# A hybrid decoder step on one core: products of the first weight tile row by row, with the next token group's transposes, squares and scalings between them

## The chip, the core and the metric

The kernel runs on one core of a Trainium2 chip. The metric is the time of one execution in device microseconds (us). TensorE, ScalarE, VectorE, GpSimd and SyncE each work through a queue of their own in order and meet only at semaphores. In profile rows PE is TensorE's matmul, PEld its weight load, ACT ScalarE, DVE VectorE, POOL GpSimd and SP SyncE.

## What is computed

The reference is one step of a decoder layer for 1024 new prompt tokens with 16 meta tokens before them, and for 8 running sequences of 4 tokens: 1072 tokens of 1024 features, in fp32. Cut to what the change touches:

```python
xn = rmsnorm(h, norm_mix)        # h * rsqrt(mean(h*h) + 1e-6) * norm_mix
z = xn @ w_in                    # 1024 -> 3592 features
...                              # short convolutions, gated delta net, state updates
h = h + concat(y_a, y_b) @ w_out
u = relu(rmsnorm(h, norm_ffn) @ w_up)
h = h + (u * u) @ w_down         # then a last rmsnorm
```

The change lies in the first norm and in the products of `xn` with the first 128 columns of `w_in`.

## The kernel before

**Precision.** Each fp32 operand of a large product is split into a high part, rounded to the matmul's type, and a low part, the remainder. A product is three matmuls into one bank: high by high, low by high, high by low (`dense_part`, lines 1334 to 1336). One such triple for one 128-feature row `k` of one token group is called a product row here; eight of them sum into one bank.

**Token groups and tiles.** Tokens lie in nine tiles: tile 0 has the 32 sample and 16 meta tokens, tiles 1 to 8 have 128 prompt tokens each. Three groups take three tiles each: 304, 384 and 384 columns. The input comes token-major. SyncE's queue loads tiles 0, 1 and 2 alone, then the first weight tile, then tiles 3 to 5 in one DMA (line 703) and tiles 6 to 8 in another (line 704).

**The start of the kernel, by engine.** For each group in turn:

- ScalarE squares each tile and sums along the features (line 987, followed by a read of the accumulator). After group 0's squares it splits the high part of the first weight tile (`split_high(0)`). Then for each of the eight feature rows it copies the turned row from its bank to `xn_high`, scaled by the norm weight (line 995).
- VectorE makes mean and epsilon (line 1884), GpSimd raises to the power -0.5 (line 763), and VectorE scales the tile in place (line 1890). Then for each feature row VectorE makes `xn_low` from the same bank (line 1894). This is called the split here.
- TensorE turns the three tiles of the group, one feature row at a time: three transposes into one bank (line 1361). For group 0 the eight rows have eight banks. Later groups cycle through banks 3 to 7, so that a row waits until the split of the row five before it has read the bank. After the eight rows TensorE waits for the group's last split and makes its eight product rows in banks 0, 1 and 2:

```python
                if g == 0:
                    pe.wait_ge(w_low, 1)
                pe.wait_ge(x_low, KT * (g + 1))
                dense_part(0, g, normed, range(KT))
```

Rows are numbered through the groups here, m = 8 * g + k, so rows 0 to 7 are group 0, 8 to 15 group 1, 16 to 23 group 2.

**After it.** TensorE turns the rows of the convolution weights (lines 1371 and 1373), makes the small products for the gates (1381 and 1383), and goes on to the second of the 28 weight tiles. From there the order of the work around each product group is set by tables of due steps, which the change doesn't touch. Weight loads wait for the split of the tile two before.

Of the kernel before, what the change touches and what calls it, by code (L numbers as in the profile page):

```python
# [7 lines left out]
ALU = mybir.AluOpType  # L8
ACT = mybir.ActivationFunctionType
AX = mybir.AxisListType  # L10
F32 = mybir.dt.float32
F32R = mybir.dt.float32r

P = 128
D = 1024
KT = D // P
# [5 lines left out]
EPS = 1e-6  # L22
# [5 lines left out]
GROUPS = [(0, C0 + 2 * P), (C0 + 2 * P, 3 * P), (C0 + 5 * P, 3 * P)]  # L28
GTILES = [(0, 1, 2), (3, 4, 5), (6, 7, 8)]
# [28 lines left out]
def tile_cols(t):  # L58

    return (0, C0) if t == 0 else (C0 + (t - 1) * P, P)  # L60


def kept_cols(t):

    return (0, NS) if t == 0 else (NS + (t - 1) * P, P)
# [28 lines left out]
def build(nc, x_prompt, x_sample, state_conv_a, state_conv_qkv, state_ssm, meta_tokens, norm_mix, w_in,  # L94
# [4 lines left out]
    with ctx:  # L99
# [14 lines left out]
        def place(name, shape, dt, offset):  # L114
            return nc.alloc_sbuf_tensor_at(name, shape, dt, offset=offset)

        def small(name, shape):
            size = 4
            for s in shape[1:]:
                size *= s  # L120
            t = place(name, shape, F32, at["small"])
            at["small"] += (size + 31) // 32 * 32
            assert at["small"] <= 229368, name
            return t

        def sem(name):
            return ctx.enter_context(nc.semaphore(name))

        ps_pair = [ctx.enter_context(nc.psum_tensor(f"banks{i}", [P, 2, 512], F32)) for i in range(4)]
        ps = [ps_pair[i // 2][:, i % 2, :] for i in range(8)]  # L130

        xh = place("xn_high", [P, KT, TOK], F32R, R1)
        xl = place("xn_low", [P, KT, TOK], F32R, R1 + KT * SLOT)
# [22 lines left out]
        square_out = place("square_out", [P, D], F32, RK)  # L156
# [15 lines left out]
        eye, upper = cm[:, 0:P], cm[:, P:2 * P]  # L172
# [6 lines left out]
        tn = small("tn", [P, 16])  # L179
# [5 lines left out]
        ssx = small("ssx", [P, NT])  # L185
        rx = small("rx", [P, NT])
# [96 lines left out]
        def fin_bank(r):  # L283

            return 0 if r == NT - 1 else 4 + 2 * (r % 2)
# [4 lines left out]
        x_sq = sem("x_sq"); x_pow = sem("x_pow"); x_ms = sem("x_ms"); x_scaled = sem("x_scaled")  # L290
        x_turned = sem("x_turned"); x_high = sem("x_high"); x_low = sem("x_low")
# [48 lines left out]
        def in_bank(n, g):  # L340
            return ps[(3 * n + g) % 4]

        def out_bank(n, g):
            return ps[(n % 2) * 3 + g]
# [143 lines left out]
        def x_tile(t):  # L488
            return x_small[0:C0, :] if t == 0 else x_big[:, t - 1, :]

        def x_arrived(eng, t):
            if t == 0:
                eng.wait_ge(s_xin[0], 32)
            elif t <= 2:
                eng.wait_ge(s_xin[t], 16)
            else:
                eng.wait_ge(s_xin[2 + t // 3], 16)

        def turn_bank(g, k):

            m = KT * g + k
            return k if g == 0 else 3 + (m - KT) % 5

        def rows(t):
            return C0 if t == 0 else P
# [45 lines left out]
        def round_step(u):  # L551

            if u < FIRST_ROUND:
                return 0, 0
            if u < NEXT_ROUND:
                return 1, u - FIRST_ROUND + 1
            return 2 + (u - NEXT_ROUND) // STEPS, (u - NEXT_ROUND) % STEPS + 1
# [404 lines left out]
        def _(act):  # L962
# [11 lines left out]
            def split_high(n):  # L974

                act.wait_ge(w_load[n % 2], 16 * (n // 2 + 1))
                if n >= 2:
                    act.wait_ge(acc_done, 3 * (n - 1))
                act.activation(w_h[n % 2][:, :, :], w_raw[n % 2][:, :, :], ACT.Copy).then_inc(w_high, 1)  # L979

            for g, (c0, w) in enumerate(GROUPS):

                for t in GTILES[g]:
                    x_arrived(act, t)
                    if t:
                        act.wait_ge(x_sq, t)
                    act.activation(square_out[0:rows(t), :], x_tile(t), ACT.Square,
                                   accum_out=ssx[0:rows(t), t:t + 1]).then_inc(x_sq, 1)
                if g == 0:
                    split_high(0)  # L990
                    act.wait_ge(rows_kept, 1)

                for k in range(KT):
                    act.wait_ge(x_turned, KT * g + k + 1)
                    act.activation(xh[:, k, c0:c0 + w], ps[turn_bank(g, k)][:, 0:w], ACT.Copy,
                                   scale=tn[:, k:k + 1]).then_inc(x_high, 1)
            act.wait_ge(s_row, 128)
            act.activation(ab_w[:, :, 0:8], ab_raw[:, :, :], ACT.Copy).then_inc(ab_hi, 1)
            split_high(1)
# [209 lines left out]
            for n in range(N_IN):  # L1209
# [3 lines left out]
                for g in range(3):  # L1213
# [12 lines left out]
                    t, s = round_step(u)  # L1226
# [88 lines left out]
            for r, t in enumerate(FIN):  # L1315
                c = kept_cols(t)[1]
# [3 lines left out]
                for half in range(2):  # L1320
                    ins = act.activation(yt[r % NY][0:c, 512 * half:512 * half + 512], ps[fin_bank(r) + half][0:c, :],
                                         ACT.Square, accum_out=sc["sso"][0:c, t, half:half + 1])
# [4 lines left out]
        def _(pe):  # L1327
            def dense_part(n, g, rhs, ks, first=0, last=KT - 1):

                c0, w = (GROUPS if n < N_IN else KEPT_GROUPS)[g]  # L1330
                bank = in_bank(n, g) if n < N_IN else out_bank(n, g)
                for k in ks:
                    hi, lo = rhs(k)
                    pe.matmul(bank[:, 0:w], w_h[n % 2][:, k, :], hi[:, c0:c0 + w], start=(k == first), stop=False)  # L1334
                    pe.matmul(bank[:, 0:w], w_h[n % 2][:, k, :], lo[:, c0:c0 + w], start=False, stop=False)  # L1335
                    ins = pe.matmul(bank[:, 0:w], w_l[n % 2][:, k, :], hi[:, c0:c0 + w], start=False, stop=(k == last))  # L1336
                    if k == last:
                        ins.then_inc(acc_done, 1)
# [7 lines left out]
                return xh[:, k, :], xl[:, k, :]  # L1346


            for g, (c0, w) in enumerate(GROUPS):
                for k in range(KT):  # L1350
                    if g == 0 and k == 0:
                        pe.wait_ge(rows_kept, 1)
                    m = KT * g + k
                    if g:

                        pe.wait_ge(x_low, m - 4 if m >= KT + 5 else m - KT + 4)
                    for t in GTILES[g]:
                        o, c = tile_cols(t)
                        if k == 0:
                            pe.wait_ge(x_scaled, t + 1)  # L1360
                        ins = pe.transpose(ps[turn_bank(g, k)][:, o - c0:o - c0 + c], x_tile(t)[:, P * k:P * k + P],
                                           eye[0:c, 0:c])
                    ins.then_inc(x_turned, 1)
                if g == 0:
                    pe.wait_ge(w_low, 1)
                pe.wait_ge(x_low, KT * (g + 1))
                dense_part(0, g, normed, range(KT))

            pe.wait_ge(s_row, 128)
            for f in range(QKVW // P):  # L1370
                ins = pe.transpose(ps[3][:, 28 * f:28 * f + 28], rows_q[:, P * f:P * f + P], eye[0:28, 0:28])
            for f in range(CONV // P):
                ins = pe.transpose(ps[4][:, 19 * f:19 * f + 19], rows_a[:, P * f:P * f + P], eye[0:19, 0:19])
# [3 lines left out]
            for g, (c0, w) in enumerate(GROUPS):  # L1377
# [4 lines left out]
                for k in range(KT):  # L1382
                    ins = pe.matmul(ps[6 + g % 2][0:16, 0:w], ab_w[:, k, 0:16], xl[:, k, c0:c0 + w], start=False,
                                    stop=(k == KT - 1))
# [299 lines left out]
            for n in range(N_IN):  # L1684
                kind, i, _ = IN_TILES[n]
                for g in range(3):
# [24 lines left out]
                    t, s = round_step(u)  # L1711
# [159 lines left out]
        def _(dve):  # L1871
# [5 lines left out]
                ins.then_inc(dve_step, 1)  # L1877
                dve.wait_ge(dve_step, steps[0])

            for g, (c0, w) in enumerate(GROUPS):  # L1880

                for t in GTILES[g]:
                    dve.wait_ge(x_sq, t + 1)
                    dve.tensor_scalar(ssx[0:rows(t), t:t + 1], ssx[0:rows(t), t:t + 1], 1.0 / D, EPS, ALU.mult,
                                      ALU.add).then_inc(x_ms, 1)
                    if t == 0:
                        dve.wait_ge(rows_turned, 1)
                        dve.tensor_copy(tn[:, :], ps[0][:, 0:16]).then_inc(rows_kept, 1)
                    dve.wait_ge(x_pow, t + 1)
                    dve.tensor_scalar(x_tile(t), x_tile(t), rx[0:rows(t), t:t + 1], None, ALU.mult).then_inc(x_scaled, 1)  # L1890

                for k in range(KT):
                    dve.wait_ge(x_high, KT * g + k + 1)
                    dve.scalar_tensor_tensor(out=xl[:, k, c0:c0 + w], in0=ps[turn_bank(g, k)][:, 0:w], scalar=tn[:, k:k + 1],  # L1894
                                             in1=xh[:, k, c0:c0 + w].bitcast(F32), op0=ALU.mult,
                                             op1=ALU.subtract).then_inc(x_low, 1)
            dve.wait_ge(rows_turned, 2)
            dve.tensor_copy(tq[:, :, :], ps[3][:, 0:336].rearrange("p (f r) -> p f r", r=28)).then_inc(rows_kept, 1)
            dve.tensor_copy(ta[:, :, :], ps[4][:, 0:76].rearrange("p (f r) -> p f r", r=19)).then_inc(rows_kept, 1)
# [429 lines left out]
            for n in range(N_IN):  # L2329
                kind, i, _ = IN_TILES[n]  # L2330
                for g in range(3):
# [30 lines left out]
                    t, s = round_step(u)  # L2362
# [183 lines left out]
```

## Time and profile before

| | |
|---|---|
| median of three runs | 1381.41 us (1381.25, 1381.41, 1383.57) |
| the profiled execution | 1384.54 us, of it the span of the trace 1382.7 us |
| TensorE busy | 1338.4 us, 97% of the span |
| VectorE, GpSimd, ScalarE busy | 60%, 39%, 30% |
| mean granted clock of TensorE | 0.988 |

A timeline row gives start and duration in us, engine, line, operation, output and inputs, and in brackets how long the engine stood idle before and what ended that. Durations of matmuls overlap, since they are pipelined: the pace is read from one start to the next. A row of a table of stretches gives the stretch, its length, the busy time of each engine with the number of instructions, the granted TensorE clock as a share of full speed, the DMA share and the GB/s moved. All durations come from the profiled execution.

### The profile page before, as it was taken

How to read it: one execution, taken by the hardware profiler on the slowest of the kernel's cores; microseconds unless marked ns; L12 is line 12 of the kernel's file. 1: busy time of each engine (PE TensorE's matmuls, PEld its weight loads, DVE VectorE, ACT ScalarE, POOL GpSimd, SP SyncE). 2: the span in 40 equal slices, each digit the busy share in tenths (PEclk: the TensorE clock that was granted, in tenths of full speed). 3: DMA queues.
4: the chain of work that ended last, by engine and by line, in shares of the span. 5: the costliest groups of instructions: out<-in, count | busy, mean ns of one | idle time of the engine just before them, and what ended most of it. 6: DMA issues, size and time to landing. Idle time of an engine off the chain costs nothing.

```text
span 1382.7 us, 22591 instructions
## 1 busy us (share of the span) xinstructions
PE 1338.4 (97%) x9089; PEld 1304.8 (94%) x9089; DVE 826.5 (60%) x1376; ACT 414.3 (30%) x812; POOL 536.0 (39%) x550
## 2 busy tenths in 40 slices
PE   5999999899999999999999999999999999999997
PEld 4899999789999999998999999999999999999997
DVE  4356679623545445545675675656756567566855
ACT  5376642212212122322122232222322223222412
POOL 2223112301111121121246657466574565745811
PEclk9999999999999999999999999999999999999999
DMA  6022455543222222222111211112111111120203
GB/s 185 23 77 71 124 148 156 122 133 111 77 77 71 83 70 67 66 63 77 46 46 31 62 47 47 47 45 63 34 59 47 41 53 47 47 62 32 77 36 121
DMA packets 161850, 99.88 MB, mean 72 GB/s; under 512 B 19639, under 2 KB 156371, under 8 KB 161746
## 3 DMA queue, kind: packets, MB, share of 16 engines
q1 hardware_dynamic: 137216, 85.31, 21.2%
q10 hardware_dynamic: 24530, 13.13, 3.5%
q8 instruction: 72, 1.18, 0.3%
q14 instruction: 32, 0.26, 0.1%
HBM read 77.62 MB, written 20.80 MB: 71 GB/s over the span
## 4 chain that ended last, share of the span: by engine, by line
PE 85%; DVE 8%; ACT 2%; issue 2%; DMA 1%; POOL 1%; SPq 1%; ACTq 0%; DVEq 0%; POOLq 0%
PE banks L1805 9%; PE banks L1807 9%; PE banks L1806 9%; PE banks L1334 8%; PE banks L1336 8%; PE banks L1335 8%; PE banks L1822 7%; PE banks L1823 7%; PE banks L1821 7%; DVE inverse L2114 2%; DVE outer L2112 2%; PE banks L1837 1%; PE banks L1502 1%; PE banks L1838 1%; PE banks L1839 1%
## 5 line engine op out<-in xcount | busy, mean ns | idle before, releaser
L1805 PE MATMUL banks<-hg_high,w_high 128*128 128x384 f32 (+1 forms) x768 | 250.1, 326 | 0.5 <-POOL w_low L903 0.5
L1807 PE MATMUL banks<-hg_high,w_low 128*128 128x384 f32 (+1 forms) x768 | 247.8, 323 | 0.0
L1806 PE MATMUL banks<-hg_low,w_high 128*128 128x384 f32 (+1 forms) x768 | 247.6, 322 | 0.0
L2449 DVE TENSOR_TENSOR hT<-hT,banks 128x528 f32<-128x528 f32 x280 | 189.4, 701 | 84.4 <-PE banks L1823 76.2
L1334 PE MATMUL banks<-xn_high,w_high 128*128 128x384 f32 (+1 forms) x672 | 228.8, 341 | 5.4 <-DVE xn_low L1894 5.4
L1335 PE MATMUL banks<-xn_low,w_high 128*128 128x384 f32 (+1 forms) x672 | 221.7, 330 | 0.0
L1336 PE MATMUL banks<-xn_high,w_low 128*128 128x384 f32 (+1 forms) x672 | 221.6, 330 | 0.0
L771 POOL TENSOR_TENSOR w_low<-w_raw,w_high 128x1024 fp32r<-128x1024 f32 x37 | 90.9, 2457 | 272.1 <-ACT w_high L979 272.1
L1805 PEld LDWEIGHTS banks<-hg_high,w_high 128*128 128x128 f32 x768 | 144.5, 188 | 2.6 <-POOL w_low L903 2.3
L1806 PEld LDWEIGHTS banks<-hg_low,w_high 128*128 128x128 f32 x768 | 144.6, 188 | 0.3 <-issue 0.3
L1807 PEld LDWEIGHTS banks<-hg_high,w_low 128*128 128x128 f32 x768 | 144.4, 188 | 0.0
L1334 PEld LDWEIGHTS banks<-xn_high,w_high 128*128 128x128 f32 x672 | 129.7, 193 | 7.7 <-DVE xn_low L1894 4.6
L922 POOL TENSOR_TENSOR w_low<-w_pair,w_high 128x256 fp32r<-128x256 f32 x140 | 104.2, 762 | 67.0 <-ACT w_high L1289 67.0
L1335 PEld LDWEIGHTS banks<-xn_low,w_high 128*128 128x128 f32 x672 | 129.8, 193 | 0.0
L1336 PEld LDWEIGHTS banks<-xn_high,w_low 128*128 128x128 f32 x672 | 129.3, 192 | 0.0
L903 POOL TENSOR_TENSOR w_low<-w_raw,w_high 128x1024 fp32r<-128x1024 f32 x31 | 79.1, 2552 | 129.3 <-ACT w_high L1271 129.3
L2428 DVE TENSOR_TENSOR u_row<-banks,h_squares 128x384 f32<-128x384 f32 (+1 forms) x96 | 50.1, 522 | 131.8 <-PE banks L1807 131.5
L1823 PE MATMUL banks<-op_high_T,w_low 128*128 128x264 f32 x448 | 127.7, 285 | 0.0
L1822 PE MATMUL banks<-op_low_T,w_high 128*128 128x264 f32 x448 | 127.7, 285 | 0.0
L1821 PE MATMUL banks<-op_high_T,w_high 128*128 128x264 f32 x448 | 127.1, 284 | 0.0
L1289 ACT ACTIVATE w_high<-w_pair 128x256 fp32r<-128x256 f32 x140 | 55.5, 415 | 177.9 <-PE banks L1807 84.7
L1823 PE MATMUL banks<-op_high_B,w_low 128*128 128x264 f32 x336 | 95.8, 285 | 0.0
(316 smaller groups left out, 2804.7 us busy)
## 6 DMA issues: line engine op xcount, KB each, us to landing
w_raw<-in_w_up SPq DMA_DIRECT2D x32, 512.0 KB, 4.1
w_pair<-in_w_down SPq DMA_DIRECT2D x32, 512.0 KB, 3.4
w_raw<-in_w_in SPq DMA_DIRECT2D x28, 512.0 KB, 4.3
w_raw<-in_w_out SPq DMA_DIRECT2D x8, 512.0 KB, 4.1
x_slice<-in_x_prompt SPq DMA_DIRECT2D x8, 512.0 KB, 4.4
out<-y_tok SPq DMA_DIRECT2D x8, 512.0 KB, 2.6
x_tok<-in_x_prompt SPq DMA_DIRECT2D x2, 1536.0 KB, 14.1
v_kept_rows<-v_feat SPq DMA_DIRECT2D x4, 536.0 KB, 3.1
```

Of the source, the lines that this page charges most:

```text
L771: pool.tensor_tensor(w_l[n % 2][:, :, :], w_raw[n % 2][:, :, :], w_h[n % 2][:, :, :].bitcast(F32), ALU.subtract).then_inc(w_low, 1)
L922: pool.tensor_tensor(set_of(w_l, b, s), set_source(n, PRODUCTS[x][0]), set_of(w_h, b, s).bitcast(F32), ALU.subtract).then_inc(w_low, 1)
L1334: pe.matmul(bank[:, 0:w], w_h[n % 2][:, k, :], hi[:, c0:c0 + w], start=(k == first), stop=False)
L1335: pe.matmul(bank[:, 0:w], w_h[n % 2][:, k, :], lo[:, c0:c0 + w], start=False, stop=False)
L1336: ins = pe.matmul(bank[:, 0:w], w_l[n % 2][:, k, :], hi[:, c0:c0 + w], start=False, stop=(k == last))
L1805: pe.matmul(bank[:, 0:w], w_h[half][:, k, :], hg_h[:, k, c0:c0 + w], start=(k == 0), stop=False)
L1806: pe.matmul(bank[:, 0:w], w_h[half][:, k, :], hg_l[:, k, c0:c0 + w], start=False, stop=False)
L1807: ins = pe.matmul(bank[:, 0:w], w_l[half][:, k, :], hg_h[:, k, c0:c0 + w], start=False, stop=(k == KT - 1))
L1821: pe.matmul(bank, high[:, j, :], op_h[name][:, j, cols], start=(j == 0), stop=False)
L1822: pe.matmul(bank, high[:, j, :], op_l[name][:, j, cols], start=False, stop=False)
L1823: ins = pe.matmul(bank, low[:, j, :], op_h[name][:, j, cols], start=False, stop=(j == FB // 2 - 1))
L2449: dve.tensor_tensor(hc, hc, both, ALU.add if sign > 0 else ALU.subtract).then_inc(acc_read_dve, 1)
```

## The change

Two tables and a number set where group 1's and group 2's work is put, by row:

```diff
+        SQUARE_AFTER = {2: 3, 4: 4, 5: 5, 7: 6, 8: 7, 9: 8}
+        SCALE_AFTER = {5: 3, 6: 4, 7: 5, 9: 6, 10: 7, 11: 8}
+        TURN_AHEAD = 5
```

ScalarE squares group 0's tiles and splits the weight as before; then it goes through the 24 rows, and squares tile 3 after row 2, tile 4 after row 4, and so on:

```diff
+            for t in GTILES[0]:
+                square_x(t)
+            split_high(0)
+            act.wait_ge(rows_kept, 1)
+            for m in range(3 * KT):
...
+                act.wait_ge(x_turned, m + 1)
+                act.activation(xh[:, k, c0:c0 + w], ps[turn_bank(g, k)][:, 0:w], ACT.Copy,
+                               scale=tn[:, k:k + 1]).then_inc(x_high, 1)
+                if m in SQUARE_AFTER:
+                    square_x(SQUARE_AFTER[m])
```

TensorE turns group 0 whole, then makes one product row at a time, each as soon as its own split is there, and after product row m it turns row m + 5. `turn_x` holds the same waits and transposes as before; the first row of a group still needs all three of its tiles scaled:

```diff
-                pe.wait_ge(x_low, KT * (g + 1))
-                dense_part(0, g, normed, range(KT))
...
+            for k in range(KT):
+                turn_x(k)
+            pe.wait_ge(w_low, 1)
+            for m in range(3 * KT):
+                pe.wait_ge(x_low, m + 1)
+                dense_part(0, m // KT, normed, [m % KT])
+                if KT <= m + TURN_AHEAD < 3 * KT:
+                    turn_x(m + TURN_AHEAD)
```

VectorE puts the mean of a tile one row ahead of its scaling, both between splits:

```diff
+            for m in range(3 * KT):
...
+                dve.wait_ge(x_high, m + 1)
+                dve.scalar_tensor_tensor(out=xl[:, k, c0:c0 + w], in0=ps[turn_bank(g, k)][:, 0:w], scalar=tn[:, k:k + 1],
+                                         in1=xh[:, k, c0:c0 + w].bitcast(F32), op0=ALU.mult,
+                                         op1=ALU.subtract).then_inc(x_low, 1)
+                if m + 1 in SCALE_AFTER:
+                    mean_x(SCALE_AFTER[m + 1])
+                if m in SCALE_AFTER:
+                    scale_x(SCALE_AFTER[m])
```

GpSimd's and SyncE's instructions are the same, in the same order.

## Rows read from the trace of the kernel before

**Rows 1.** Page, busy time, share of the span and instructions of each engine.
```profile
PE 1338.4 (97%) x9089; PEld 1304.8 (94%) x9089; DVE 826.5 (60%) x1376; ACT 414.3 (30%) x812; POOL 536.0 (39%) x550
```
**Rows 2.** Page, the chain that ended last, by engine.
```profile
PE 85%; DVE 8%; ACT 2%; issue 2%; DMA 1%; POOL 1%; SPq 1%; ACTq 0%; DVEq 0%; POOLq 0%
```
**Rows 3.** Waits of TensorE, 13 to 50 us: total, times, longest.
```profile
PE banks L1334 <- DVE xn_low L1894: 5.4, 3, 2.1
```
**Rows 4.** Stretches of the start: length, busy times, PEclk, DMA share, GB/s.
```profile
core 0: us, PE busy (x) PEld busy (x) DVE busy (x) ACT busy (x) POOL busy (x), PEclk, DMA share, GB/s
13.37:20.05 6.68, 6.68 (x22) 3.43 (x22) 3.50 (x7) 3.60 (x7) 2.15 (x1) 1.00 1.06 379
20.05:21.31 1.26, 0.00 (x0) 0.03 (x1) 0.76 (x2) 1.23 (x2) 0.00 (x0) 1.00 1.20 291
...
27.04:30.80 3.76, 3.40 (x26) 2.49 (x24) 2.62 (x5) 3.23 (x7) 0.00 (x0) 1.00 0.00 0
30.80:32.53 1.73, 0.00 (x1) 0.01 (x1) 1.68 (x5) 1.69 (x4) 0.00 (x0) 1.00 0.00 0
32.53:38.38 5.85, 5.85 (x25) 5.81 (x26) 2.52 (x6) 2.30 (x4) 1.66 (x3) 0.71 0.02 4
...
43.86:49.62 5.76, 5.76 (x24) 5.51 (x25) 0.00 (x0) 0.01 (x1) 0.00 (x0) 0.74 0.00 0
49.62:58.39 8.77, 8.77 (x65) 5.54 (x64) 0.65 (x2) 0.90 (x2) 2.74 (x5) 1.00 0.23 62
```
**Rows 5.** Timeline of TensorE, starts of products over 304 and 384 columns.
```profile
22.21 0.46 PE L1334 MATMUL banks<-xn_high,w_high 128*128 128x304 f32 x1
22.46 0.46 PE L1335 MATMUL banks<-xn_low,w_high 128*128 128x304 f32 x1
...
26.62 0.30 PE L1334 MATMUL banks<-xn_high,w_high 128*128 128x304 f32 x1
26.76 0.30 PE L1335 MATMUL banks<-xn_low,w_high 128*128 128x304 f32 x1
...
36.81 0.34 PE L1334 MATMUL banks<-xn_high,w_high 128*128 128x384 f32 x1
36.98 0.34 PE L1335 MATMUL banks<-xn_low,w_high 128*128 128x384 f32 x1
```
**Rows 6.** Timeline of ScalarE, one row and two squares.
```profile
15.65 0.52 ACT L995 ACTIVATE xn_high<-banks,tn 128x304 fp32r<-128x304 f32 x1 [0.37 <-PE banks L1361]
...
20.50 1.05 ACT L987 ACTIVATE square_out<-x_tok 128x1024 f32<-128x1024 f32 x1
...
21.73 1.06 ACT L987 ACTIVATE square_out<-x_tok 128x1024 f32<-128x1024 f32 x1
```
**Rows 7.** Issue of line 703's DMA (tiles 3 to 5), and its landing.
```profile
3.05 0.58 SPq L703 DMA_DIRECT2D x_tok<-in_x_prompt  x1
...
DMA to landing us min/median/max: 12.5/12.5/12.5
```
**Rows 8.** Timeline of VectorE, a split, a mean and a scaling.
```profile
16.20 0.53 DVE L1894 SCALAR_TENSOR_TENSOR xn_low<-banks,tn,xn_high 128x304 fp32r<-128x304 f32 x1 [0.35 <-ACT xn_high L995]
...
21.67 0.15 DVE L1884 TENSOR_SCALAR ssx<-ssx 128x1 f32<-128x1 f32 x1 [0.50 <-ACT square_out L987]
22.49 0.75 DVE L1890 TENSOR_SCALAR x_tok<-x_tok,rx 128x1024 f32<-128x1024 f32 x1 [0.66 <-POOL rx L763]
```
**Rows 9.** Timeline of TensorE's weight loads, fifteen transposes of group 1.
```profile
26.90 1.70 PEld L1361 LDWEIGHTS banks<-c_main,x_tok 128*128 128x128 f32 x15
```
**Rows 10.** Timeline of TensorE near the end, first products behind a row of transposes.
```profile
1359.01 0.38 PE L1837 MATMUL banks<-u_last_high,w_last_high 128*128 128x288 f32 x1
1359.23 0.29 PE L1838 MATMUL banks<-u_last_low,w_last_high 128*128 128x288 f32 x1
1359.36 0.30 PE L1839 MATMUL banks<-u_last_high,w_last_low 128*128 128x288 f32 x1
```
**Rows 11.** Stretches near the end: products with transposes between, then transposes alone.
```profile
1358.22:1370.40 12.18, 12.18 (x98) 12.14 (x96) 6.04 (x16) 3.80 (x12) 1.65 (x3) 1.00 0.30 120
1370.40:1374.67 4.27, 3.18 (x26) 2.42 (x24) 2.06 (x5) 2.26 (x7) 0.54 (x1) 1.00 0.32 129
```

More of the change, by code:

```diff
@@ L979, in split_high, with square_x @@
                 act.activation(w_h[n % 2][:, :, :], w_raw[n % 2][:, :, :], ACT.Copy).then_inc(w_high, 1)
[L981 to L996, printed above, removed]
+            def square_x(t):
+                x_arrived(act, t)
+                if t:
+                    act.wait_ge(x_sq, t)
+                act.activation(square_out[0:rows(t), :], x_tile(t), ACT.Square,
+                               accum_out=ssx[0:rows(t), t:t + 1]).then_inc(x_sq, 1)
+            for t in GTILES[0]:
[3 more added lines that the diff above has]
+            for m in range(3 * KT):
+                g, k = m // KT, m % KT
+                c0, w = GROUPS[g]
+                act.wait_ge(x_turned, m + 1)
[3 more added lines that the diff above has]
+                    square_x(SQUARE_AFTER[m])
             act.wait_ge(s_row, 128)
@@ L1346, in normed, with turn_x @@
                 return xh[:, k, :], xl[:, k, :]
[L1349 to L1365, printed above, removed]
-                pe.wait_ge(x_low, KT * (g + 1))
-                dense_part(0, g, normed, range(KT))
+            def turn_x(m):
+                g, k = m // KT, m % KT
+                c0 = GROUPS[g][0]
+                if m == 0:
+                    pe.wait_ge(rows_kept, 1)
+                if g:
+                    pe.wait_ge(x_low, m - 4 if m >= KT + 5 else m - KT + 4)
+                for t in GTILES[g]:
+                    o, c = tile_cols(t)
+                    if k == 0:
+                        pe.wait_ge(x_scaled, t + 1)
+                    ins = pe.transpose(ps[turn_bank(g, k)][:, o - c0:o - c0 + c], x_tile(t)[:, P * k:P * k + P],
+                                       eye[0:c, 0:c])
+                ins.then_inc(x_turned, 1)
+            for k in range(KT):
[6 more added lines that the diff above has]
+                    turn_x(m + TURN_AHEAD)
             pe.wait_ge(s_row, 128)
@@ L1878, in link, with mean_x @@
                 dve.wait_ge(dve_step, steps[0])
[L1880 to L1896, printed above, removed]
+            def mean_x(t):
+                dve.wait_ge(x_sq, t + 1)
+                dve.tensor_scalar(ssx[0:rows(t), t:t + 1], ssx[0:rows(t), t:t + 1], 1.0 / D, EPS, ALU.mult,
+                                  ALU.add).then_inc(x_ms, 1)
@@ new lines, in scale_x @@
+            def scale_x(t):
+                dve.wait_ge(x_pow, t + 1)
+                dve.tensor_scalar(x_tile(t), x_tile(t), rx[0:rows(t), t:t + 1], None, ALU.mult).then_inc(x_scaled, 1)
+            for t in GTILES[0]:
+                mean_x(t)
+                if t == 0:
+                    dve.wait_ge(rows_turned, 1)
+                    dve.tensor_copy(tn[:, :], ps[0][:, 0:16]).then_inc(rows_kept, 1)
+                scale_x(t)
+            for m in range(3 * KT):
+                g, k = m // KT, m % KT
+                c0, w = GROUPS[g]
+                dve.wait_ge(x_high, m + 1)
[6 more added lines that the diff above has]
+                    scale_x(SCALE_AFTER[m])
```

## The prediction

> **What bounds the kernel now.** I read the page first, then the waits of TensorE, then stretches of the start, then single starts. On the page TensorE is busy for 97% of the span [rows 1], and it carries 85% of the chain that ended last [rows 2]. So time is won only where TensorE stands still or runs slowly. The change touches the stretch from 13.4 to 49.6 us. The reader is to see two losses there.
>
> The first is standing still. The first products of each of the three token groups wait for the vector engine's last split row, 5.4 us in three waits [rows 3]. Two of them are the stretches without PE work, 20.05 to 21.31 and 30.80 to 32.53 [rows 4].
>
> The second is the clock. A product over 304 columns starts 0.25 us after the one before it at 22.21, and 0.14 us after it at 26.62 [rows 5]: these are 1.2 and 2.4 GHz. The clock column reads 1.00 in the first stretches although the pace is slow, so up to 26.62 us the spacing has to be read instead. After that the column shows 0.71 and 0.74 in the second and third group of products, that is 2 x (1 - 0.71) x 5.85 = 3.4 us and 2 x (1 - 0.74) x 5.76 = 3.0 us of them at half pace, and 1.00 in the transposes of group 1 [rows 4]. The fall in the second group came after a pause of 1.73 us [rows 4], and in the first group the clock rose only after 5 us of products (21.31 to 26.62).
>
> **The change, step by step.** It adds no arithmetic and no DMA: 72 transposes, 72 products, nine squares and nine scalings stay. The order on three engines changes, and each is an in-order queue.
>
> *ScalarE.* Square 3 now stands behind row 2, square 4 behind row 4, square 5 behind row 5. A row takes 0.52 us, a square with its read 1.23 (from 20.50 to 21.73) [rows 6]. Row 2 starts at 15.65 as before, because the transposes of group 0 wait for neither. The DMA of tiles 3 to 5 was issued at 3.05 and landed 12.5 us later, at 15.6 [rows 7], so square 3 doesn't wait. Then: square 3 to 17.40, rows 3 and 4 to 18.44, square 4 to 19.67, row 5 to 20.19, square 5 to 21.42, row 6 to 21.94, row 7 to 22.46. Row 7, for whose split all products of group 0 used to wait, is itself late now.
>
> *VectorE.* A split starts 0.55 us after its row and takes 0.53; a mean takes 0.15; the scaling starts 0.82 after the mean (GpSimd's power lies between) and takes 0.75 [rows 8]. Split 6 runs 21.97 to 22.50, mean 5 to 22.65, scaling 4 to 23.40, split 7 to 23.93, scaling 5 to 24.68. Power 5 is ready at 22.50 + 0.82 = 23.32 and costs nothing. GpSimd and SyncE keep their orders.
>
> *TensorE up to there.* Products 0 to 3 no longer wait for split 7. They start at 20.05 instead of 21.31, and 12 x 0.25 = 3.0 us later, at 23.1, the row of transposes 8 is next. It needs tiles 3 to 5 scaled, and product row 4 is queued behind it. So a new wait stands here, 23.1 to 24.7: 1.6 us in place of the 1.26 at 20.05, with four product rows already done.
>
> *TensorE from 24.7 on.* Sixteen pairs (transposes of row m+5, products of row m) and four last product rows. At the high clock a transpose takes 1.70/15 = 0.113 us, a row 0.34 [rows 9]. Products take 3 x 0.14 = 0.42 or 3 x 0.17 = 0.52 [rows 5]. Changing from transposes to products costs once 0.22 - 0.13 = 0.09 us (1359.01 to 1359.23, against 1359.23 to 1359.36), read near the end of the kernel, where both alternate already [rows 10]. Sum: 4 x 0.85 + 12 x 0.95 + 4 x 0.52 = 16.9 us, so 41.6.
>
> *What could be late inside it.* With row 8 at 25.2, the three squares and three scalings of group 2 end at 31.97 by the same durations. Transposes 16 are due at 24.7 + 4 x 0.85 + 4 x 0.95 = 31.9, so 0.1 us of waiting. Splits 8 to 11 are ready before their products. The waits for the last split and the slow bank-bound rows of transposes (3.40 us busy in 3.76 [rows 4]) are then covered by products. The end is 41.7 instead of 49.6, **7.9 us sooner**, if the clock is high from 24.7 on.
>
> *The clock.* Nothing in this trace shows three transposes and three products in turn at the low clock, so its cost needs bounds. Lower end 0: products 0 to 3 have raised it. Upper end of this case: it is low for another 3.4 us, as long as the slow stretch of the second group, and half of that, 1.7 us, is lost. I take the middle, 0.85: the nearest rows are the three groups of products, each of which raised the clock after 3 to 5 us. Saving: 7.9 - 0.85 = **7.0 us**. A clock that stays low is a rival below.
>
> *Afterwards.* TensorE is busy for all of 49.62 to 58.39 [rows 4]. All that follows (the projection's copies, the next weight's split, the loads that wait for it) hangs on semaphores of this stage, so it moves along whole.
>
> **The sum.** The profiled execution took 1384.54 us around a span of 1382.7; 7.0 less is 1377.5. It stands 3.1 above the median of the runs shown, 1381.41 (they spread over 2.3). I carry the saving to the median: **1374.4 us**.
>
> **Rivals.** *1. The clock stays low (slower).* Place: the sixteen pairs. Mechanism: transposes don't raise the clock, and now no product row stands without them. For it: 22 transposes on end, 13.37 to 20.05 (0.30 us each), did not raise it, and products at once followed at 0.25 [rows 4, 5]. Against it: once high, the clock was kept at 1.00 by rows of transposes between products (1358 to 1370) and even by a stretch of transposes alone (1370 to 1375) [rows 11]. Transposes therefore count for something. In a low pair of 1.87 us products still fill 0.96. Price: a transposing row takes 0.91, product rows 0.76 or 0.96 (0.25 x 384/304 a product), the switch 0.15 (0.09 at the high clock, at most twice that). 4 x 1.8 + 12 x 2.0 + 4 x 0.96 is 35.0, so the end is 59.7, **10 us later: 1391**; with the small switch it is 1 us less. It decides where about half of the sixteen pairs are slow.
>
> The Trainium skill, page "TensorE: Matmul & The Clock Gate", Part 4 (PE-mode transpose), speaks for this rival: the full clock does not engage for transposes, which don't count as busy in the same way. By that rule alone the sum would be this rival's; the trace agrees at 13.37 to 20.05 and disagrees at 1370 to 1375, where 24 transposes kept 1.00.
>
> *2. The clock rises half way (no change).* Eight slow pairs cost 4 x (1.8 - 0.85) + 4 x (2.0 - 0.95) = 8.0 us and eat the 7.9: **1381.5**. It needs a rise as late as 40 us, later than any in the rows.
>
> *3. The gain is swallowed later (no change).* VectorE has 8% of the chain [rows 2], so some later stage is bound by it. If its work there hung on something that doesn't move, TensorE would wait longer: about **1381**. Against it: its work all follows from this stage and starts earlier by the same 7 us.
>
> **Chances.** Forecast 0.71, rival 1 0.17, rival 2 0.07, rival 3 0.05. The forecast's own range is 1371.9 (7.9 saved, and half of the 3.1 above) to 1377.5 (6.2 saved, and the runs' spread of 2.3). From 1371.9 to 1383.0 the two cases without change are in it too, 0.83 together; rival 1 is left out. A measurement of this kernel tells about 0.2%, 2.8 us, from no change: faster 0.71, same 0.12, slower 0.17.
>
> **What would show it.** Right: no wait for split 7 at 20 us; one wait of TensorE on the scaling of tile 5, 1 to 2 us long, ending near 24.7; pairs at 0.85 and 0.95 us; the last product near 42; the next weight tile's first product near 51 instead of the 58.4 at which the last stretch of [rows 4] ends. ScalarE's row 7 near 21.9 and VectorE's scaling 5 ending near 24.7 prove the first two steps. Wrong: product spacings of 0.25 and 0.32 us through the pairs (rival 1), a change of spacing in the middle (rival 2), a start 7 us sooner but a later wait grown by as much (rival 3).

## The result, and the profile after

The changed kernel takes 1372.19 us, the median of five runs (1370.15 to 1374.12), against 1381.41 for the kernel before. The ratio is 0.9931, with an interval of [0.9916, 0.9945]; on 1381.41 that is 9.5 us less, between 7.6 and 11.6. The forecast was 7.0 less. On a second chip the same kernel gave 1373.19 against 1382.08, a ratio of 0.9936 [0.992, 0.9952].

The profiled execution took 1372.78 us around a span of 1371.0. The page first, the busy time by engine.

```profile
PE 1330.6 (97%) x9089; PEld 1298.5 (95%) x9089; DVE 826.4 (60%) x1376; ACT 414.2 (30%) x812; POOL 537.0 (39%) x550
```

Nothing was added and nothing taken away [rows 1]: the same 9089 matmuls, and TensorE is 97% busy as before. Of the 11.7 us that the span lost, TensorE was idle for 3.9 less and busy for 7.8 less: the same work at a higher clock, or overlapped more closely. Where, the stretches of the start tell (columns as in [rows 4]).

```profile
13.18:19.51 6.33, 6.33 (x22) 3.51 (x23) 2.64 (x6) 5.10 (x11) 2.57 (x2) 1.00 1.03 395
19.51:22.45 2.94, 2.94 (x15) 2.94 (x13) 2.25 (x6) 2.94 (x7) 1.64 (x3) 1.00 1.07 268
22.45:23.96 1.51, 0.60 (x5) 0.15 (x4) 1.45 (x3) 0.42 (x2) 0.67 (x1) 1.00 0.10 29
23.96:27.04 3.08, 3.08 (x25) 3.07 (x26) 1.27 (x4) 2.72 (x5) 0.55 (x1) 1.00 0.00 0
27.04:36.84 9.80, 9.71 (x67) 8.85 (x66) 8.85 (x18) 7.18 (x15) 1.97 (x2) 1.00 0.01 3
...
39.87:48.81 8.94, 8.94 (x65) 5.71 (x65) 0.65 (x2) 0.90 (x2) 2.74 (x5) 1.00 0.22 60
```

The stage ends at 39.87 us, where the rows of the convolution weights begin; before it was 49.62 [rows 4]. One long pause is left, in the stretch from 22.45 to 23.96. Before there were three: 1.26 and 1.73 us [rows 4], and one ahead of group 2's products:

```profile
42.00:43.86 1.86, 0.00 (x0) 0.00 (x0) 1.81 (x4) 1.86 (x4) 0.32 (x1) 0.90 0.00 0
```

No stretch shows 0.71 or 0.74. (From 19.51 to 22.17 the products are slow although the column reads 1.00; as in the kernel before, the spacing has to be read there.) The next weight tile begins at 48.81 instead of 58.56, first the kernel before, then the changed one:

```profile
58.56 0.30 PE L1334 MATMUL banks<-xn_high,w_high 128*128 128x304 f32 x1
...
48.81 0.30 PE L1342 MATMUL banks<-xn_high,w_high 128*128 128x304 f32 x1
```

So the 9.75 us are still there, whole.

TensorE's timeline around that pause shows how the clock and the pairs went.

```profile
19.51 0.60 PE L1342 MATMUL banks<-xn_high,w_high 128*128 128x304 f32 x1
...
21.94 0.39 PE L1342 MATMUL banks<-xn_high,w_high 128*128 128x304 f32 x1
22.17 0.30 PE L1343 MATMUL banks<-xn_low,w_high 128*128 128x304 f32 x1
22.31 0.30 PE L1344 MATMUL banks<-xn_high,w_low 128*128 128x304 f32 x1
22.45 0.65 PE L1369 MATMUL banks<-c_main,x_tok 128*128 128x128 f32 x2
23.96 0.33 PE L1369 MATMUL banks<-c_main,x_tok 128*128 128x128 f32 x1 [0.86 <-DVE x_tok L1902]
24.04 0.38 PE L1342 MATMUL banks<-xn_high,w_high 128*128 128x304 f32 x1
...
24.55 0.49 PE L1369 MATMUL banks<-c_main,x_tok 128*128 128x128 f32 x3
24.79 0.39 PE L1342 MATMUL banks<-xn_high,w_high 128*128 128x304 f32 x1
25.02 0.30 PE L1343 MATMUL banks<-xn_low,w_high 128*128 128x304 f32 x1
25.15 0.30 PE L1344 MATMUL banks<-xn_high,w_low 128*128 128x304 f32 x1
25.29 0.49 PE L1369 MATMUL banks<-c_main,x_tok 128*128 128x128 f32 x3
...
27.04 0.42 PE L1342 MATMUL banks<-xn_high,w_high 128*128 128x384 f32 x1
27.90 0.42 PE L1342 MATMUL banks<-xn_high,w_high 128*128 128x384 f32 x1
```

The reader is to see four things. The spacing of products falls to 0.14 us at 22.17, in product row 3 and ahead of the pause, and it is still 0.13 behind it (25.02 to 25.15). Two of the three transposes of row 8 run before the pause: only the third waits for tile 5. A pair over 304 columns takes 0.75 us (24.04 to 24.79), and one over 384 takes 0.86 (27.04 to 27.90). Nothing stands for a wait for split 7.

ScalarE and VectorE ahead of the pause:

```profile
16.59 1.06 ACT L990 ACTIVATE square_out<-x_tok 128x1024 f32<-128x1024 f32 x1 [0.60 <-DMA x_tok<-in_x_prompt]
...
17.64 0.90 ACT L1001 ACTIVATE xn_high<-banks,tn 128x304 fp32r<-128x304 f32 x2
18.44 1.05 ACT L990 ACTIVATE square_out<-x_tok 128x1024 f32<-128x1024 f32 x1
```

```profile
22.63 0.53 DVE L1914 SCALAR_TENSOR_TENSOR xn_low<-banks,tn,xn_high 128x304 fp32r<-128x304 f32 x1
23.15 0.75 DVE L1902 TENSOR_SCALAR x_tok<-x_tok,rx 128x1024 f32<-128x1024 f32 x1
```

Square 3 does wait in this execution, 0.60 us for its DMA. But a square holds up the row behind it for 1.05 us only (16.59 to 17.64), and two rows the next square for 0.80 (17.64 to 18.44), so ScalarE catches up, and tile 5 is scaled at 23.90. The weight loads of TensorE show what is left to wait for between the pause and the end of the stage:

```profile
29.88 0.19 PEld L1342 LDWEIGHTS banks<-xn_high,w_high 128*128 128x128 f32 x1 [0.26 <-DVE xn_low L1914]
31.07 0.19 PEld L1342 LDWEIGHTS banks<-xn_high,w_high 128*128 128x128 f32 x1 [0.30 <-DVE xn_low L1914]
```

These are product rows 11 and 12, each waiting for its own split.

### The profile page after: what moved, and what is told of

Same layout as the page of the kernel before. It is cut to its first block, busy times and chain, and to the rows that moved or that the text cites. A ratio compares the mean times of both kernels' runs of the same rounds, so it can differ in the third digit from the quotient of the medians.

```text
span 1371.0 us, 22591 instructions
## 1 busy us (share of the span) xinstructions
PE 1330.6 (97%) x9089; PEld 1298.5 (95%) x9089; DVE 826.4 (60%) x1376; ACT 414.2 (30%) x812; POOL 537.0 (39%) x550
## 4 chain that ended last, share of the span: by engine, by line
PE 85%; DVE 7%; DMA 2%; ACT 2%; issue 2%; POOL 1%; SPq 1%; DVEq 0%; ACTq 0%; POOLq 0%
PE banks L1818 9%; PE banks L1820 9%; PE banks L1819 9%; PE banks L1342 8%; PE banks L1344 8%; PE banks L1343 8%; PE banks L1835 7%; PE banks L1836 7%; PE banks L1834 7%; DVE inverse L2138 2%; DVE outer L2136 2%; PE banks L1850 1%; PE banks L1515 1%; PE banks L1851 1%; PE banks L1852 1%
```

## The experiments

For each run I read two things: the total, and the length of the stage in its trace, from the first transposes with all of group 0 scaled (13.37 us before [rows 4], 13.18 after) to the rows of the convolution weights. The length is 36.25 us before and 26.69 in the changed kernel.

**Which part brings the gain.** Three kernels take parts of the change.

The first makes only the products row by row; the transposes stay a group ahead, squares and scalings stay as before:

```diff
-                pe.wait_ge(x_low, KT * (g + 1))
-                dense_part(0, g, normed, range(KT))
+                for k in range(KT):
+                    pe.wait_ge(x_low, KT * g + k + 1)
+                    dense_part(0, g, normed, [k])
```

> Only the product rows change: each waits for its own split, but the transposes of a group still stand together ahead of its products, and the squares and scalings stay behind the splits of the group before. Theory (the gain needs all three moves: a product row, the next transposes, and scalings early enough for them): the 1.26 us before group 0's products goes, but the transposes of group 1 then wait for the scaling of tile 5, which ends at about 26.2 us as before, so the pause moves there; 1 to 2 us faster than before, about 1380. Rival (going row by row is the gain): the three waits of 5.4 us go, 5 us or more faster, 1376 or less.

Measured: 1375.54 us (nine runs), ratio 0.9964 [0.9949, 0.998], stage 30.17 us. The theory missed, and the rival's time was met. The wait did move to the scaling of tile 5, as the theory had it. TensorE's timeline shows what it left out:

```profile
21.67 0.45 PE L1338 MATMUL banks<-xn_high,w_high 128*128 128x304 f32 x1
21.92 0.34 PE L1339 MATMUL banks<-xn_low,w_high 128*128 128x304 f32 x1
...
24.34 0.27 PE L1365 MATMUL banks<-c_main,x_tok 128*128 128x128 f32 x1
25.08 0.33 PE L1365 MATMUL banks<-c_main,x_tok 128*128 128x128 f32 x1 [0.47 <-DVE x_tok L1899]
26.56 1.64 PE L1365 MATMUL banks<-c_main,x_tok 128*128 128x128 f32 x13 [1.15 <-DVE x_tok L1899]
```

The products of group 0 raise the clock at 21.92, the last five product rows of the group take 0.42 us each instead of 0.76, and the two pauses behind them don't lower it again: the products of groups 1 and 2 all run at 0.17. TensorE still waits (1.6 us here alone), but its products start sooner and none of them runs at half pace later.

The second takes the changed kernel's whole order of TensorE, so products by row and transposes between them, with the squares and scalings of before:

```diff
-            for t in GTILES[0]:
-                square_x(t)
+            for g, (c0, w) in enumerate(GROUPS):
+                for t in GTILES[g]:
...
```

> The changed kernel's order on TensorE, with the squares and scalings of before. Theory: transposes 8 now stand ahead of product row 4, and wait for the scaling of tile 5 until about 26 us; transposes 16 stand ahead of product row 12 and wait for three squares that come only after row 15; two pauses of 3 to 6 us, and a clock that falls in them: 3 to 5 us slower than before, about 1385. Rival (transposes between products are the gain by themselves): 5 us or more faster than before.

Measured: 1384.64 us (twelve runs), ratio 1.0027 [1.0015, 1.0039], stage 38.87 us; the theory was met. Each transposing row of the next group now stands ahead of product rows that could have run, and its tiles are scaled late. Before the pairs start, TensorE's timeline shows three pauses with one transpose between each, and products at the low clock behind them:

```profile
24.75 0.33 PE L1365 MATMUL banks<-c_main,x_tok 128*128 128x128 f32 x1 [1.09 <-DVE x_tok L1899]
26.23 0.47 PE L1365 MATMUL banks<-c_main,x_tok 128*128 128x128 f32 x1 [1.15 <-DVE x_tok L1899]
26.36 0.60 PE L1338 MATMUL banks<-xn_high,w_high 128*128 128x304 f32 x1
26.76 0.46 PE L1339 MATMUL banks<-xn_low,w_high 128*128 128x304 f32 x1
```

The third takes the changed kernel's ScalarE and VectorE, with TensorE's order of before:

```diff
+            for g in range(3):
+                for k in range(KT):
+                    turn_x(KT * g + k)
...
+                pe.wait_ge(x_low, KT * (g + 1))
+                dense_part(0, g, normed, range(KT))
```

> The changed kernel's order on ScalarE and VectorE, with TensorE's order of before (a group's transposes, the wait for its last split, its products). Theory: the squares between the rows delay split 7 from 21 to about 23.3 us, and with it all products of group 0, and splits 11 to 15 likewise; the scalings that come sooner end no wait, because transposes follow the products: 2 to 5 us slower than before, 1383 to 1386. Rival (the earlier scalings are the gain): 2 us or more faster.

Measured: 1385.27 us (twelve runs), ratio 1.0031 [1.0016, 1.0046], stage 39.08 us; the theory was met. In its trace the wait for a group's last split is longer than before (8.3 us in three waits, against 5.4 [rows 3]), since squares and scalings now stand ahead of the splits.

A fourth kernel leaves out only that the transposes go between: products row by row and squares and scalings moved, with the transposes a group ahead.

```diff
-            for m in range(3 * KT):
-                pe.wait_ge(x_low, m + 1)
-                dense_part(0, m // KT, normed, [m % KT])
-                if KT <= m + TURN_AHEAD < 3 * KT:
-                    turn_x(m + TURN_AHEAD)
+            for g in range(3):
...
+                for k in range(KT):
+                    pe.wait_ge(x_low, KT * g + k + 1)
+                    dense_part(0, g, normed, [k])
```

> The changed kernel with a group's transposes together again ahead of its product rows; rows and scalings as in the change. Theory: the pauses before the products and the wait for scalings are covered, what is left is the bank-bound pace of the transposes (0.53 us a row instead of 0.33, for 3 rows of each group) and the split's pace behind them; 5 to 6.5 us faster than before, 1375 to 1376.5, so the transposes between the products are worth 3 to 4 us. Rival (without transposes between products nothing is won): within 2 us of before.

Measured: 1376.51 us (ten runs), ratio 0.997 [0.9954, 0.9985], stage 29.79 us. That is at the edge of the theory's range and no better than the first kernel (0.9964). Its trace still has two pauses of 0.96 us among the transposes of group 1, with products at the low clock behind them, which the theory had taken as covered. So the parts don't add up. The products by row bring 5 us alone. The moved squares and scalings alone lose 4, and on top of products by row they change nothing that the intervals can tell. Transposes between, which no run has without products by row, turn the 5 us won by those into 4 lost. Both together, on top of products by row, bring another 4 to 5. Transposes between products need tiles that are scaled early, and tiles scaled early are of no use until transposes go between.

**Whether alternation holds the clock low.** TURN_AHEAD 8 puts the transposes of row 8 behind product row 0, while the clock is still low, so that the pairs start at 1.2 GHz.

```diff
-        TURN_AHEAD = 5
+        TURN_AHEAD = 8
```

> Transposes stand eight rows ahead instead of five, so that transposes 8 come behind product row 0: from there on, at the low clock, every product row has a row of transposes behind it. Theory (product rows raise the clock with transposes between them too): a wait for the scaling of tile 5 until about 23.9 us, then pairs at about 1.65 us that turn to 0.75 us within about 4 us; the last product 2 to 4 us later than in the changed kernel, about 6 us faster than before, 1374 to 1376. Rival (transposes keep the clock low, rival 1 of the prediction): pairs at 1.65 and 1.85 us to the end, slower than before by 2 us or more.

Measured: 1375.12 us (five runs), ratio 0.9957 [0.9944, 0.997], stage 28.02 us. TensorE's timeline:

```profile
23.86 0.60 PE L1342 MATMUL banks<-xn_high,w_high 128*128 128x304 f32 x1
...
24.77 0.84 PE L1369 MATMUL banks<-c_main,x_tok 128*128 128x128 f32 x3
25.26 0.60 PE L1342 MATMUL banks<-xn_high,w_high 128*128 128x304 f32 x1
...
26.66 0.46 PE L1342 MATMUL banks<-xn_high,w_high 128*128 128x304 f32 x1
26.95 0.30 PE L1343 MATMUL banks<-xn_low,w_high 128*128 128x304 f32 x1
27.09 0.30 PE L1344 MATMUL banks<-xn_high,w_low 128*128 128x304 f32 x1
27.23 0.49 PE L1369 MATMUL banks<-c_main,x_tok 128*128 128x128 f32 x3
27.48 0.38 PE L1342 MATMUL banks<-xn_high,w_high 128*128 128x304 f32 x1
```

Two low pairs of 1.40 us, then the spacing is 0.14 and a pair takes 0.82 and 0.75. The total is the theory's, and the stage is only 1.3 us longer than the changed kernel's, where 2 to 4 were expected. That is rival 1 of the prediction put to the test in its own place, and it falls: alternation from the low clock raises it within 3.1 us (23.86 to 26.95). The second kernel above shows the same with more delay: its pairs start at the low clock twice, and the spacing is that of the high clock after 6.0 us (26.36 to 32.36) and 5.0 us (41.31 to 46.27). The Trainium skill, page "TensorE: Matmul & The Clock Gate", Part 4 (PE-mode transpose), has it that the full clock doesn't engage for transposes; the 22 transposes ahead of the products agree with that again (13.67 to 20.00). Of products with transposes between them it says nothing, and with those the clock rose. A low pair costs 1.40 where the rival's price was 1.8: three low transposes took 0.49 (24.77 to 25.26), not the 0.91 that group 0's, with the short tile 0 among them, had suggested.

**What the clock alone is worth.** The kernel before, with twelve products into a bank that nobody reads, put behind the transposes of group 1 and of group 2, where the pauses are:

```diff
+                if g:
+                    for _ in range(12):
+                        pe.matmul(ps[2][:, 0:C0 + 2 * P], w_h[0][:, 0, :], xh[:, 0, 0:C0 + 2 * P], start=True, stop=True)
```

> The kernel before, with twelve products over 304 columns more behind the transposes of group 1 and of group 2, into a bank that nothing reads; they are 1.7 us of work inside the pauses of 1.73 and 1.86 us. They add work and remove no wait. Theory (half of the gain is the clock, which falls because of the pauses): the products of groups 1 and 2 go at 0.17 us throughout, 1.7 + 1.5 us are won: about 3 us faster than before, 1378. Rival (the gain is the pauses alone, the clock falls on its own): no change or up to 0.5 us slower, with the slow products still there.

Measured: 1377.97 us (eleven runs), ratio 0.997 [0.9953, 0.9987], stage 32.89 us, 3.4 shorter than before. The stretches of the products of group 1 and of group 2, which took 5.85 us at 0.71 and 5.76 at 0.74 before [rows 4]:

```profile
32.63:36.92 4.29, 4.29 (x24) 4.26 (x25) 2.30 (x6) 2.31 (x4) 1.65 (x3) 1.00 0.02 6
42.54:46.92 4.38, 4.38 (x24) 4.13 (x24) 0.00 (x0) 0.01 (x1) 0.00 (x0) 1.00 0.00 0
```

The added products only fill waits, and yet the kernel got faster. These two stretches are 2.9 us shorter, against 3.2 for half of the 3.4 and 3.0 us at half pace. The other 0.5 us of the stage lies in group 0, which the edit doesn't touch: there the clock rose 3.9 us after the first product (21.98 to 25.89), before 5.2 (21.31 to 26.48). So the clock in groups 1 and 2 is about a third of the gain. Group 0 adds to that: 20 of its products went at 0.25 us before and 10 in the changed kernel, which is 1.1 us, but by the spread just seen such a difference need not come from the change.

**Whether TensorE bounds the pairs.** The changed kernel with each transpose of groups 1 and 2 issued twice:

```diff
+                    for _ in range(2 if g else 1):
+                        ins = pe.transpose(ps[turn_bank(g, k)][:, o - c0:o - c0 + c], x_tile(t)[:, P * k:P * k + P],
+                                           eye[0:c, 0:c])
```

> The changed kernel with each transpose of groups 1 and 2 issued twice to the same place: 48 transposes more. Theory (TensorE is the bound in the pairs, and a transpose costs 0.11 us there; the 0.09 us for changing over that the prediction added is the last transpose counted twice): each pair grows by 0.33 us, to 1.07 and 1.19, 5.3 us in all: 1377.5. Rival (a row of transposes is covered by the weight loads or by other engines' pace): under 2 us slower than the changed kernel, 1374 or less.

Measured: 1380.2 us (twelve runs), ratio 0.9994 [0.9983, 1.0004], stage 30.49 us. Inside the stage the theory holds:

```profile
24.88 0.39 PE L1342 MATMUL banks<-xn_high,w_high 128*128 128x304 f32 x1
...
25.39 0.82 PE L1370 MATMUL banks<-c_main,x_tok 128*128 128x128 f32 x6
25.96 0.39 PE L1342 MATMUL banks<-xn_high,w_high 128*128 128x304 f32 x1
```

A pair takes 1.08 us instead of 0.75: 0.11 for each added transpose, so TensorE bounds the pairs. The stage is 3.8 us longer and not 5.3, because the added transposes also fill the 0.86 us of pause and the 0.6 us of waits for a split. The total missed: it is 8 us above the changed kernel's.

**Whether the last waits can go.** Squares and scalings one row earlier, transposes four rows ahead:

```diff
-        SQUARE_AFTER = {2: 3, 4: 4, 5: 5, 7: 6, 8: 7, 9: 8}
-        SCALE_AFTER = {5: 3, 6: 4, 7: 5, 9: 6, 10: 7, 11: 8}
-        TURN_AHEAD = 5
+        SQUARE_AFTER = {2: 3, 3: 4, 4: 5, 6: 6, 7: 7, 10: 8}
+        SCALE_AFTER = {4: 3, 5: 4, 6: 5, 8: 6, 9: 7, 12: 8}
+        TURN_AHEAD = 4
```

> The changed kernel with the squares of tiles 3, 4 and 5 behind rows 2, 3 and 4, of tiles 6, 7 and 8 behind rows 6, 7 and 10, the scalings moved to match, and transposes four rows ahead. Theory (what is left in the stage are the wait for the scaling of tile 5, 1.2 us, and two waits for splits, 0.6 us): both go, 1.5 us faster than the changed kernel, about 1370.7. Rival (product rows 3 to 7 now wait for their own splits, which come later): no faster than the changed kernel.

Measured: 1371.22 us (six runs), ratio 0.9932 [0.9916, 0.9948], stage 25.14 us, 1.5 shorter than the changed kernel's. The total can't tell the two apart.

**Four once more, on one chip.** The first two kernels below are the changed kernel and the one just shown. In the third only group 2's transposes are issued twice (the line above with `g == 2`); the fourth is the one with both groups' twice.

> The changed kernel once more, on one chip with the next three. Both theories: a median between 1370 and 1374 us, the rows of the convolution weights from 39.9 us on.

> The order with squares and scalings one row earlier and four rows ahead, beside the changed kernel. Theory: its stage ends 1.4 us sooner (38.5 us), and since everything behind the stage moves along whole, its median is 1.4 us below the changed kernel's, 1370.8 +- 1. Rival: the 1.4 us are taken back by a later wait, and both medians agree within 0.7 us.

> Only group 2's transposes are issued twice. Theory: eight pairs grow by 3 x 0.11 = 0.33 us; none of these transposes can fill the wait for tile 5, and three of these pairs hold the 0.6 us of waits for a split, which get filled. So the stage ends 2.0 to 2.7 us later than the changed kernel's (41.9 to 42.6 us), and the total is longer by the same 2.0 to 2.7 us, about 1374.5. Rival (doubled transposes cost more behind the stage than in it): a total 4 us or more above that, 1378 or later, with more than four stretches at 1.2 GHz behind the stage.

> Both groups' transposes twice, beside the changed kernel on the same chip. Its stage ended at 43.9 us before, 4.1 later than the changed kernel's, while its total was 8 longer. Theory: the stage's 4.1 us are all that the edit costs, and the rest was the chip or the execution: 1376.3 +- 1.5. Rival: the excess comes again, 1379 or more; then the doubled transposes change the clock's stretches far behind the stage.

| | median us (runs) | ratio to before | stage us |
|---|---|---|---|
| changed kernel | 1373.19 (6) | 0.9936 [0.992, 0.9952] | 25.96 |
| one row earlier | 1370.76 (6) | 0.9924 [0.9907, 0.9941] | 25.84 |
| group 2 twice | 1370.7 (6) | 0.9923 [0.9905, 0.9941] | 28.42 |
| both groups twice | 1381.01 (12) | 0.9986 [0.997, 1.0002] | 30.79 |

The changed kernel's median came out as expected; its stage is 0.7 us shorter than in its first execution, where square 3 had waited 0.60 us for its DMA and here didn't. The earlier squares did not shorten the stage here as they had (25.84 against 25.96): in this execution square 3 waited 1.12 us for its DMA, in the first one of that order it didn't wait. The intervals overlap too, so whether the earlier squares are worth 1 us stays open. Group 2's doubled transposes make the stage 2.5 us longer than the changed kernel's beside it, as expected, but the total is no longer for it: neither theory nor rival is met, and with six runs that lie 6.5 us apart (1368.56 to 1375.04) a median doesn't carry 2 us. The excess of the kernel with both groups twice came again, 7.8 us with 4.8 in the stage; that is the rival's time, but not yet its mechanism. Over all twelve runs, the total (from the ratio) follows the stage's length within 3 us, save for this kernel's two, which lie 3.5 and 5 us above it.

For the clock's part in that, each trace is cut into stretches of 5 us from 50 us to the end of its span, and (1 - PEclk) x 5 is added up. Before it is 12.5 us, in the changed kernel's two executions 8.8 and 10.6, with the doubled transposes 15.2 and 12.4. These losses lie mostly in a few places (near 65, 225, 265, 540, 650, 1310 and 1370 us) and differ from one execution to the next. In the first execution with both groups twice they exceed the changed kernel's by 4.6 to 6.4 us, enough for its excess; in the second by 1.8 to 3.6. There another cause adds to it, which the section on the hardware shows. Why this kernel should meet these more often than the others is not settled.

## Why the prediction came out as it did

*Direction and mechanism: right, the size too small.* No wait for split 7 is left, one wait on the scaling of tile 5 stands in its place, the pairs run at the high clock, and what follows moves along whole. The saving was put at 7.0 us and measured at 9.5. In the trace the stage ends 9.75 us sooner, where the step had 7.9 less 0.85 for the clock. The step that failed is the price of the sixteen pairs, with the loss set down for the clock next to it. The 2.7 us between come out of the prediction's own terms:

- *TensorE from 24.7 on*, the mis-sized term. Pairs of 0.85 and 0.95 us were really 0.75 and 0.86. The change-over of 0.09 us was counted on top of a transposing row of 0.34, but the first product after a change-over overlaps the last transpose: from start to start it is 0.24 + 0.23 + 0.13 + 0.14 = 0.74 (24.55, 24.79, 25.02, 25.15, 25.29), with the change-over in it. With the first pair (below) left out, that is 3 x 0.10 + 12 x 0.09 = 1.4 us.
- *ScalarE and VectorE.* Square 3 waited 0.60 us where the step said that it doesn't wait. Yet from one start to the next a row took 0.40 us (17.64 to 18.44 for two), where I took the 0.52 of a row that stands alone, and a square 1.05, where I took the 1.23 between two squares on end [rows 6]. VectorE's instructions on end overlap as well (split 6 to the end of scaling 5 took 2.44, from 21.46 to 23.90, and not 2.71), and the whole start was 0.19 sooner. Tile 5 was scaled at 23.90, not 24.68: 0.7 us earlier for TensorE.
- *TensorE up to there.* I took row 8's transposes as one block behind tile 5. The code waits tile by tile, two of them ran during the wait, and the first pair was 0.26 us shorter.
- *What could be late inside it.* "Splits 8 to 11 are ready before their products" failed: rows 11 and 12 waited for their splits, 0.26 and 0.33 us beyond a pair of 0.86, where 0.1 us was put down elsewhere. That is 0.5 us the other way. The last row is 0.1 us the other way too.
- *The clock.* Between 0 and 1.7 us I took 0.85 lost. It was 0: the clock rose at 22.17, after 2.7 us of products at the low clock (19.51 to 22.17), and the pause of 0.86 us on PE didn't lower it. That it rose ahead of the pause is in part luck: in group 0 of the other runs it rose between 1.9 us (the products by row alone, 20.00 to 21.92) and 5.2 us (before) after the first product.

0.7 + 0.3 + 1.4 - 0.6 + 0.85 is 2.65, so the 2.7 is accounted for. From there the profiled executions differ by another 2.0 us (11.8 in all). The clock's loss behind the stage differs by more than that, 12.5 - 8.8 = 3.7, and in a second execution of the changed kernel it was 10.6: this part changes from one execution to the next, and no run ties it to the change.

*Rival 1* (the clock stays low) was the danger worth its chance, and the run with the transposes eight rows ahead refutes it. *Rival 2* falls with the same run and with the rise at 22.17. *Rival 3* is refuted by 48.81 against 58.56: the next weight tile's first product is 9.75 us sooner as well, and the whole time is 9.5 us shorter. *That its parts would lose without one another* was not foreseen: the sum was made of the whole change, and it is only as a whole that it gains more than the products by row do.

*The range.* The measurement lies on its lower edge of 1371.9: 1381.41 x 0.9931 is 1371.88, and the median is 1372.19. That end was built on 7.9 us at most, with the change-over counted twice in it. The pair's price had no bound from below, although [rows 9, 10] gave one: with the 0.09 hidden in the row of 0.34, a pair is 0.76 or 0.86.

## What to carry to other kernels

Where one engine fills what another consumes, waiting for each piece instead of the whole set also breaks one long pause into short ones, and here the clock that was kept was about a third of the gain. Price a repeated pair from start to start of the same instruction: a row's own duration and a change-over read beside it may hold the same overlap twice. Moving the producers earlier and letting the consumer alternate may each lose, or win nothing, without the other, and win together, so such parts are to be tried together before one is dropped.

## What the runs showed of the hardware

**Which of two instructions starts first can cost 2.1 us.** The scaling of tile 2 on VectorE and the low part of the first weight tile on GpSimd fall together near 13 us. VectorE's and GpSimd's timelines, first of the changed kernel on the second chip:

```profile
12.58 0.75 DVE L1902 TENSOR_SCALAR x_tok<-x_tok,rx 128x1024 f32<-128x1024 f32 x1 [0.67 <-POOL rx L767]
```
```profile
12.78 2.76 POOL L775 TENSOR_TENSOR w_low<-w_raw,w_high 128x1024 fp32r<-128x1024 f32 x1 [0.23 <-ACT w_high L983]
```

and then of the kernel with both groups twice:

```profile
13.06 2.82 DVE L1903 TENSOR_SCALAR x_tok<-x_tok,rx 128x1024 f32<-128x1024 f32 x1 [0.67 <-POOL rx L767]
```
```profile
12.99 2.34 POOL L775 TENSOR_TENSOR w_low<-w_raw,w_high 128x1024 fp32r<-128x1024 f32 x1
```

Where VectorE starts first it takes 0.75 us, and GpSimd 2.76. Where GpSimd is first, by 0.07 us, it takes 2.34, VectorE 2.82, and the transposes behind start at 15.94 instead of 13.39. The trace of the kernel with moved squares and scalings alone shows the same (13.16 and 13.24, 2.82 us); the other twelve don't. The Trainium skill, page "SBUF — State Buffer", section "SBUF: two separate sides", says that the two engines share one pair of ports, for VectorE's operations of some kinds, as an exclusive lock, and that whichever starts first has it for its whole instruction. The rows agree. The change doesn't touch this. Both starts hang on loads (of the tiles and of the first weight tile) that land at other times in each execution, so it is one source of the spread (in two of fourteen traces), and it is why the stages above are measured from the transposes on.

**What lowered the clock and what kept it.** Kept: 0.86 us without PE work in the changed kernel, and in the kernel with products by row alone 0.47 and 1.15, and later 0.87 and 1.15, with one transpose between each time. Lowered: 1.09 and 1.15 behind an earlier 0.70 with one transpose each between, and two pauses of 0.96 with three transposes between in the kernel with transposes a group ahead (products at 0.32 from 30.01 us on). The length of the pause alone doesn't tell these apart. In the kernel before, group 2's transposes end at 41.79, and 2.07 us later its products run at 0.74 [rows 4]. In the kernel with moved squares and scalings alone, the same transposes and the same pause kept the clock:

```profile
48.72:50.80 2.08, 0.00 (x1) 0.00 (x1) 2.02 (x4) 2.08 (x5) 0.32 (x1) 1.00 0.00 0
50.80:55.19 4.39, 4.39 (x25) 4.14 (x25) 0.00 (x0) 0.01 (x1) 0.00 (x0) 1.00 0.00 0
```

So a pause of this kind can lower the clock and need not; what decides was not measured by itself.
